# Hybrid trunk: x brought in by channels, 1/rms applied where the first half's products leave, stick values first with the decays, new instruction orders

## The chip, the cores and the metric

The kernel runs on the 8 cores of one Trainium2 chip. Every core runs the same program on its own window of tokens and writes 128 of the 1024 rows. The time is the device time of the slowest core in microseconds (us). Three runs of the kernel before gave 494.13, 493.17 and 495.18 us, median 494.13. The trace is of one profiled execution, on core 3, the slowest of it.

## The reference, cut to what matters

```python
def rms_norm(x, gain):
    y = x * lax.rsqrt(jnp.mean(x * x, axis=-1, keepdims=True) + EPS)
    return y * gain

h = rms_norm(x, norm1)                       # (1, 1024, 1024)
proj = h @ w_in                              # one combined input projection
(sb_q, sb_k, sb_v, dn_qkv, dn_z, dn_a, dn_b, hg_q, hg_f, hg_i, hg_g) = jnp.split(proj, idx, axis=-1)
sb_o = rms_norm(stick_breaking_attention(sb_q, sb_k, sb_v), sb_gain)
dn_qkv = silu(causal_depthwise_conv(dn_qkv, dn_conv))        # 4 taps
dn_g = -exp(dn_a_log) * softplus(dn_a + dn_dt_bias);  dn_beta = sigmoid(dn_b)
dn_o = rms_norm(gated_delta_rule(l2(q), l2(k), v, dn_g, dn_beta), dn_gain) * silu(dn_z)
hg_o = rms_norm(hgrn2_recurrence(silu(hg_q), hg_k, hg_i, log_f), hg_gain) * sigmoid(hg_g)
x = x + concat([sb_o, dn_o, hg_o]) @ w_out
x = x + (silu(h2 @ w_gate) * (h2 @ w_up)) @ w_down           # h2 = rms_norm(x, norm2)
return rms_norm(x, final_norm)
```

Since 1/rms is one number for each token, `h @ w` equals `((x * norm1) @ w)` with every token's row scaled by its 1/rms.

## The kernel before, in words

A core works on a window of 1024 tokens: half 0 is the first 512, half 1 the last 512, and only the last 128 tokens are its own. Products are called by kind, half and number. K, V, Q are keys, values and queries of the gated DeltaNet, SK, SV, SBQ those of stick-breaking attention, F, HI, HGQ, Z, G the gates and inputs of the recurrence, and AB the 8 columns from which decays and betas come. A product of kind K, V, SK or F is 24 matmuls of 512 columns (8 slices of the width, each three times: high by high, low by high, high by low, since fp32 is worked as a rounded high part and a rest). HI and SV are token by channel: two products a half, each 48 matmuls of 256 columns.

Each engine runs a list of instructions written by hand in the blocks `@block.sync`, `@block.gpsimd`, `@block.scalar`, `@block.vector` and `@block.tensor`. They meet in semaphores. Nothing reorders them: an instruction that waits holds all behind it on its engine. In short:

- SyncE (SP) issues the DMAs: rows of x, then one weight slot after another into a ring of NR = 4 slots (`ring_load`, L289 to L298), each when the product four slots back is done. In the same queue stand the round trips through memory of the decay rows (`store_decays`, `load_decays`) and of the 32x32 blocks (`store_blocks` to `load_inverses`).
- ScalarE (ACT) rounds each slot to its high part (`split_high`, L595), VectorE (DVE) subtracts for the low part (`split_low`, L469). The first four low parts are made on GpSimd (POOL).
- The norm is done by tiles of 128 tokens: ACT squares and sums (L575), takes the root (L576), DVE scales by 1/rms and gain (`norm_scaled`, L1015), PE transposes the tile to channels (`norm_turn`, L1487), ACT takes the high part (L589) and DVE the low part (`norm_low`, L1020).
- After a K or V product ACT copies it out and makes the first tap of the convolution (L607 with a scale), DVE the other three taps (`convolve`, L1063), ACT the sigmoid (L710), POOL the product with it (`swish`, L480).
- `key_key` on PE makes the keys' products by head (L1600, L1605), ACT squares them (`key_squares`), DVE makes the matrix `mt` (`scaled_keys`, L1088). When all four heads are through, the diagonal blocks go out and come back, and DVE inverts them by forward substitution, 31 steps of two instructions (`substitute`, L1108 and L1109). Then the inverses go out turned (`turned_inverses` on ACT, L719) and come back, and `level_32` (L1616, then L1622 and L1625), `level_64` on PE and `level_x32` (L1121) to `level_y64` on DVE build the larger inverses. They must be there before the recurrence of the half, `key_state`, `new_value`, `state_update`.

`product(e, name, (step, work), ...)` places other PE work after a slice of a product. Two banks of PSUM take the products in turn, so a product waits until the one before the last is taken out.

## Time and profile before

| what | us |
|---|---|
| median of 3 runs | 494.13 |
| the profiled execution's own time | 491.53 |
| its span from the first to the last instruction, core 3 | 489.8 |
| PE busy | 434.4 (89%) |
| DVE busy | 343.2 (70%) |
| ACT busy | 267.2 (55%) |
| POOL busy | 76.3 (16%) |
| spans of the eight cores | 478.7 to 489.8 |

An engine's busy time is a sum over its instructions; what it does not show is who waited for whom. For that the prediction uses the view by stretches of time, the groups of instructions by line, the chain of waits and the timeline of one engine. Times in these views count from the start of the span.

### The profile page before, as it was taken

How to read it: one execution, taken by the hardware profiler on the slowest of the kernel's cores; microseconds unless marked ns; L12 is line 12 of the kernel's file. 1: busy time of each engine (PE TensorE's matmuls, PEld its weight loads, DVE VectorE, ACT ScalarE, POOL GpSimd, SP SyncE). 2: the span in 40 equal slices, each digit the busy share in tenths (PEclk: the TensorE clock that was granted, in tenths of full speed). 3: DMA queues.
4: the chain of work that ended last, by engine and by line, in shares of the span. 5: the costliest groups of instructions: out<-in, count | busy, mean ns of one | idle time of the engine just before them, and what ended most of it. 6: DMA issues, size and time to landing. Idle time of an engine off the chain costs nothing.

```text
span 489.8 us, 7773 instructions; the slowest of 8 cores (478.7 to 489.8 us)
## 1 busy us (share of the span) xinstructions
PE 434.4 (89%) x3017; PEld 370.2 (76%) x3017; DVE 343.2 (70%) x585; ACT 267.2 (55%) x461; POOL 76.3 (16%) x90
## 2 busy tenths in 40 slices
PE   1798979999974998989999878899999899999994
PEld 1597868798943777877897658799874799998993
DVE  1788676588972556587589969535575799878984
ACT  3698765632742145485642375265434677577563
POOL 7262222050000012111140221105010100000000
PEclk9999998999988799999999989999999999999999
DMA  6821521335137011422434232059979999999701
GB/s 210 304 91 52 161 90 44 91 83 130 44 65 188 1 44 45 146 69 87 108 107 130 83 68 61 1 176 287 307 279 294 343 345 337 337 342 337 270 1 43
DMA packets 26804, 75.94 MB, mean 155 GB/s; under 512 B 13760, under 2 KB 13840, under 8 KB 22032
## 3 DMA queue, kind: packets, MB, share of 16 engines
q1 hardware_dynamic: 26768, 75.45, 49.2%
q8 instruction: 24, 0.39, 0.3%
q14 instruction: 12, 0.10, 0.1%
HBM read 73.33 MB, written 2.11 MB: 154 GB/s over the span
## 4 chain that ended last, share of the span: by engine, by line
PE 52%; DVE 23%; ACT 9%; DMA 9%; issue 5%; SPq 1%; POOL 0%; DVEq 0%; ACTq 0%
PE banks L1882 6%; PE banks L1884 5%; PE banks L1883 5%; PE banks L1516 4%; DVE pages L1109 4%; PE banks L1518 4%; PE banks L1517 4%; DVE area L1108 4%; DVE ring_l L469 3%; DMA ring_plain<-in_w_down 3%; DMA pages<-in_x 2%; DMA ring_plain<-in_w_channels 2%; PE banks L1868 2%; DVE area L1063 2%; PE banks L1667 2%
## 5 line engine op out<-in xcount | busy, mean ns | idle before, releaser
L1516 PE MATMUL banks<-act_h,ring_h 128*128 128x512 f32 (+1 forms) x200 | 82.9, 414 | 3.2 <-ACT area L646 2.4
L1517 PE MATMUL banks<-act_l,ring_h 128*128 128x512 f32 (+1 forms) x200 | 78.1, 391 | 0.0
L1518 PE MATMUL banks<-act_h,ring_l 128*128 128x512 f32 (+1 forms) x200 | 78.1, 391 | 0.0
L1063 DVE SCALAR_TENSOR_TENSOR area<-area 128x512 f32<-128x512 f32 (+1 forms) x60 | 40.7, 678 | 23.1 <-ACT area L607 21.6
L1516 PEld LDWEIGHTS banks<-act_h,ring_h 128*128 128x128 f32 x200 | 39.0, 195 | 12.5 <-issue 3.2
L1518 PEld LDWEIGHTS banks<-act_h,ring_l 128*128 128x128 f32 x200 | 38.6, 193 | 8.1
L469 DVE TENSOR_TENSOR ring_l<-ring_plain,ring_h 128x1024 fp32r<-128x1024 f32 x28 | 34.4, 1230 | 13.8 <-ACT ring_h L595 13.6
L1517 PEld LDWEIGHTS banks<-act_l,ring_h 128*128 128x128 f32 x200 | 39.0, 195 | 6.2
L1569 PE MATMUL banks<-ring_h,act_h 128*128 128x256 f32 x128 | 38.4, 300 | 3.4 <-ACT area L654 3.4
L595 ACT ACTIVATE ring_h<-ring_plain 128x1024 fp32r<-128x1024 f32 x32 | 33.8, 1058 | 12.8 <-DMA ring_plain<-in_w_channels 12.6
L1571 PE MATMUL banks<-ring_h,act_l 128*128 128x256 f32 x128 | 36.7, 287 | 0.0
L1570 PE MATMUL banks<-ring_l,act_h 128*128 128x256 f32 x128 | 36.7, 287 | 0.0
L1569 PEld LDWEIGHTS banks<-ring_h,act_h 128*128 128x128 f32 x128 | 25.0, 195 | 5.5 <-ACT area L654 3.8
L1109 DVE TENSOR_TENSOR pages<-pages,area 64x31 f32<-64x31 f32 (+15 forms) x62 | 27.5, 444 | 2.1
L1882 PE MATMUL banks<-pages_rounded 128*128 128x256 f32 x96 | 27.6, 287 | 0.0
L1883 PE MATMUL banks<-pages_rounded 128*128 128x256 f32 x96 | 27.1, 283 | 0.0
L1570 PEld LDWEIGHTS banks<-ring_l,act_h 128*128 128x128 f32 x128 | 25.0, 196 | 0.1
L1571 PEld LDWEIGHTS banks<-ring_h,act_l 128*128 128x128 f32 x128 | 25.0, 195 | 0.0
L480 POOL TENSOR_TENSOR act_plain<-area 128x512 f32<-128x512 f32 (+1 forms) x8 | 7.5, 936 | 110.1 <-ACT area L710 110.1
L1108 DVE TENSOR_TENSOR area<-pages 64x31 f32<-64x31 f32 (+15 forms) x62 | 22.6, 364 | 1.8
L710 ACT ACTIVATE area<-area 128x512 f32<-128x512 f32 (+1 forms) x20 | 11.4, 568 | 22.6 <-DVE area L1063 22.4
L1487 PE MATMUL banks<-area,pages 128*128 128x128 f32 x64 | 11.1, 330 | 13.8 <-POOL area L442 10.6
(338 smaller groups left out, 1128.4 us busy)
## 6 DMA issues: line engine op xcount, KB each, us to landing
ring_plain<-in_w_channels SPq DMA_DIRECT2D x28, 512.0 KB, 4.2
ring_plain<-in_w_tokens SPq DMA_DIRECT2D x18, 512.0 KB, 5.3
ring_plain<-in_w_down SPq DMA_DIRECT2D x6, 1024.0 KB, 11.6
pages<-in_w_up SPq DMA_DIRECT2D x5, 1024.0 KB, 17.1
act_plain<-in_w_gate SPq DMA_DIRECT2D x5, 1024.0 KB, 14.9
pages<-in_x SPq DMA_DIRECT2D x8, 512.0 KB, 8.9
act_plain<-in_w_out SPq DMA_DIRECT2D x2, 2048.0 KB, 17.6
pages<-in_w_gate SPq DMA_DIRECT2D x3, 1024.0 KB, 14.8
```

Source lines behind the costliest of these rows:

```text
L469: signal(e.tensor_tensor(whole_, ring_plain[:, 1, r % NR], ring_h[:, r % NR].bitcast(F32), ALU.subtract), "first_low" if r < NR else "ring ...
L1063: ins = e.scalar_tensor_tensor(out=dst, in0=raw[:, n % 2, tap:tap + width], scalar=cw[:, tap, ch:ch + 1], in1=dst, op0=ALU.mult, op1=ALU.add)
L1108: settle(e, e.tensor_tensor(tmp, column, row, ALU.mult), "dve_own")
L1109: ins = e.tensor_tensor(below, below, tmp, ALU.subtract)
L1516: e.matmul(to[:, cols], wh[:, k, :], act_h[:, half, k, cols], start=(k == 0), stop=False, skip_group_check=True)
L1517: e.matmul(to[:, cols], wh[:, k, :], act_l[:, half, k, cols], start=False, stop=False, skip_group_check=True)
L1518: mm = e.matmul(to[:, cols], wl[:, k, :], act_h[:, half, k, cols], start=False, stop=(k == KT - 1), skip_group_check=True)
L1569: e.matmul(part, act_h[:, th, k, cols], wh, start=(k == 0), stop=False)
L1570: e.matmul(part, act_h[:, th, k, cols], wl, start=False, stop=False)
L1571: mm = e.matmul(part, act_l[:, th, k, cols], wh, start=False, stop=(k == KT - 1))
L1882: e.matmul(dst, xh, wh, start=start, stop=False, skip_group_check=True)
L1883: e.matmul(dst, xl, wh, start=False, stop=False, skip_group_check=True)
```

## The change

What it does, part by part:

- x comes in twice: `x_turned` by channels (128 channels in the partitions, 512 tokens of a half in a row), four loads of 512 KB a half; the own rows still come late for the residual. PE's transposes are gone.
- In half 0 the gain alone is put on before the product (`x_high` on ACT, `x_low` on DVE). ACT squares x by pairs of slices (`square`), DVE adds the squares to one slice (`add_squares`), PE sums them over the channels (`token_sums`), ACT takes the root, DVE inverts it and spreads it on a diagonal (`inverse_root`), PE turns it into a row repeated over all partitions (`spread_rms`), DVE copies it to SBUF (`take_rows`). Each K, V, SK and F product of half 0 then leaves PSUM on DVE, times this row (`scale`), in place of a copy on ACT; ACT's first tap (`tap`) follows from SBUF.
- In half 1 x is normalised in place before the product (`normalise`, eight slices on DVE), then split (`y_high` on ACT, `y_low` on DVE). POOL copies out the own tokens.
- AB and SV are one: 264 columns, tile by tile of 128 tokens, first in each half. In half 0 they are worked with four banks side by side as the slices of x arrive (`first_values`). AB's own products, its transposes and w_ab are gone. SV of half 1 moves from behind SBQ to ahead of K of half 1.
- The turned inverses are a copy on DVE behind the substitution, no longer an ACT instruction. The small inputs are one load. The first two weight slots are issued from ACT's queue and split on DVE.
- The weights' slots of half 0 are all loaded before the inverses' round trip; before, the last ones stood behind it.

The core of the diff:

```diff
-    half_0 = [("AB", 0)] + keys + [("V", 0), ("SK", 0), ("V", 1), ("SK", 1), ("V", 2), ("V", 3), ("SV", 0), ("SV", 1),
-                                   ("F", 0), ("F", 1), ("HI", 0), ("HI", 1)]
+    values = [("SV", i) for i in range(HT)]
+    half_0 = values + keys + [("V", 0), ("SK", 0), ("V", 1), ("SK", 1), ("V", 2), ("V", 3), ("F", 0), ("F", 1), ("HI", 0), ("HI", 1)]
...
-                for kind, h, what in (("K", 2, "store decays"), ("K", 3, "load decays"), ("V", 2, "blocks"), ("F", 1, "inverses"), ("HI", 1, "")):
+                for kind, h, what in ((("K", 1, "store decays"), ("K", 2, "load decays"), ("V", 2, "blocks"), ("HI", 1, "inverses")),
+                                      (("K", 2, "store decays"), ("K", 3, "load decays"), ("V", 2, "blocks"), ("F", 1, "inverses"), ("HI", 1, "")))[th]:
...
+        def x_low(e, k):
+            e.wait_ge(sem("act_high"), k + 1)
+            signal(e.scalar_tensor_tensor(out=act_l[:, 0, k, :], in0=xT[0][:, k, :], scalar=gain_1[:, k:k + 1], in1=act_h[:, 0, k, :].bitcast(F32), op0=ALU.mult, op1=ALU.subtract), "act_low")
+        def normalise(e, k):
+            e.wait_ge(sem("rest_turned"), 4 * 16)
+            v = xT[1][:, k, :]
+            signal(e.scalar_tensor_tensor(out=v, in0=v, scalar=gain_1[:, k:k + 1], in1=rstd_rows[1], op0=ALU.mult, op1=ALU.mult), "normalised")
+        def add_squares(e, th, step):
+            sq = chunks[th]
+            if step < 2:
+                e.wait_ge(sem("squared"), 4 * th + 2 * step + 2)
+                ins = e.tensor_tensor(sq[2 * step], sq[2 * step], sq[2 * step + 1], ALU.add)
+            elif step == 2:
+                ins = e.tensor_tensor(sq[0], sq[0], sq[2], ALU.add)
+            else:
+                ins = e.tensor_tensor(sq[0][:, 0:HALF], sq[0][:, 0:HALF], sq[0][:, HALF:], ALU.add)
...
+        def scale(e, name):
+            e.wait_ge(sem("dense_done"), INDEX[name] + 1)
+            if kind in ("K", "V"):
+                wait(e, "tapped", n - 1)
+                e.tensor_tensor(tails[:, ch, :], src[:, HALF - 3:], rstd_rows[0][:, HALF - 3:], ALU.mult)
+                dst = raw[:, n % 2, 3:]
...
+            signal(e.tensor_tensor(dst, src, rstd_rows[0], ALU.mult), "scaled")
...
+                if i == B - 2:
+                    e.wait_ge(sem("sub"), th + 1)
+                    signal(e.tensor_copy(s_m[th][0:n, :].rearrange("p (c r) -> p r c", r=B), s_t[th][0:n, :].rearrange("p (r c) -> p r c", c=B)), "sub_t")
...
+            first_values(e)
+            token_sums(e, 0)
+            product(e, ("K", 0, 0), (4, lambda: spread_rms(e, 0)))
+            product(e, ("K", 0, 1), (6, lambda: decay_pe(e, 0)))
+            product(e, ("K", 0, 2))
+            product(e, ("K", 0, 3), (5, lambda: token_sums(e, 1)))
             product(e, ("V", 0, 0), (5, lambda: key_key(e, 0, 0)))
+            product(e, ("SK", 0, 0), (1, lambda: spread_rms(e, 1)), (7, lambda: key_key(e, 0, 1)))
+            product(e, ("V", 0, 1), (6, lambda: key_key(e, 0, 2)))
+            product(e, ("SK", 0, 1), (4, lambda: value_turn(e, 0, 0)), (6, lambda: key_key(e, 0, 3)))
...
+            for i in range(HT):
+                product(e, ("SV", 1, i))
```

How the orders move. On VectorE, between the last matrix `mt` of half 0 (L1088 before, L1157 after) and the first step of the substitution (L1108, after L1177), there stand before three convolution groups, weight splits (L469) and turned values (L1149):

```order
L1088 SCALAR_TENSOR_TENSOR pages<-banks,area,pages 128x128 x4
L469 TENSOR_TENSOR ring_l<-ring_plain,ring_h 128x1024
L1093 TENSOR_TENSOR area<-area 128x16
L1094 TENSOR_SCALAR area<-area 128x16
L1149 TENSOR_TENSOR pages<-banks,area 128x4x128
L1063 SCALAR_TENSOR_TENSOR area<-area 128x512 x3
L469 TENSOR_TENSOR ring_l<-ring_plain,ring_h 128x1024
L1149 TENSOR_TENSOR pages<-banks,area 128x4x128
L1063 SCALAR_TENSOR_TENSOR area<-area 128x512 x3
```

and after the change (L1084 and L1091 are `scale`, L1036 is `normalise`, L1132 the convolution, L474 the split, L1220 the turned values):

```order
L1220 TENSOR_TENSOR pages<-banks,area 128x4x128
L1084 TENSOR_TENSOR area<-banks,area 128x3
L1091 TENSOR_TENSOR area<-banks,area 128x512
L474 TENSOR_TENSOR ring_l<-ring_plain,ring_h 128x1024
L1036 SCALAR_TENSOR_TENSOR act_plain<-act_plain,area 128x512 x2
L1132 SCALAR_TENSOR_TENSOR area<-area 128x512 x3
L1220 TENSOR_TENSOR pages<-banks,area 128x4x128
L1036 SCALAR_TENSOR_TENSOR act_plain<-act_plain,area 128x512 x2
L1084 TENSOR_TENSOR area<-banks,area 128x3
L1091 TENSOR_TENSOR area<-banks,area 128x512
```

Between the same two convolutions there are now two scalings and four normalisations more.

In the K stage of half 0 on the same engine, from the second convolution to the fourth, the adds of half 1's squares (L1049, L1051, L1053) stand between K's convolutions, and PE's `token_sums(e, 1)` waits for the last of them:

```order
L1132 SCALAR_TENSOR_TENSOR area<-area 128x512 x3
L1049 TENSOR_TENSOR area<-area 128x1024
...
L1084 TENSOR_TENSOR area<-banks,area 128x3
L1091 TENSOR_TENSOR area<-banks,area 128x512
L474 TENSOR_TENSOR ring_l<-ring_plain,ring_h 128x1024
L1132 SCALAR_TENSOR_TENSOR area<-area 128x512 x3
L1049 TENSOR_TENSOR pages<-pages 128x1024
L1051 TENSOR_TENSOR area<-area,pages 128x1024
L1053 TENSOR_TENSOR area<-area 128x512
```

Before, the norm's scaling and low part (L1013, L1015, L1020) of the tiles of half 1 stood in these places.

On SyncE, around the inverses' round trip of half 0 (L330 to L343), before:

```order
L298 DMA ring_plain<-in_w_channels 128x1024 x2
L330 DMA blocks_t<-pages 64x1024
L332 DMA blocks_tt<-pages 64x1024
L340 DMA area<-blocks_t 32x16x32 x3
L343 DMA pages<-blocks_tt 32x16x32 x4
L298 DMA ring_plain<-in_w_channels 128x1024 x2
L370 DMA area<-in_mix_gain 128x1024
```

and after (L339 to L352):

```order
L308 DMA ring_plain<-in_w_sv 128x1056 x2
L308 DMA ring_plain<-in_w_channels 128x1024 x2
L339 DMA blocks_t<-area 64x1024
L341 DMA blocks_tt<-pages 64x1024
L349 DMA area<-blocks_t 32x16x32 x3
L352 DMA pages<-blocks_tt 32x16x32 x4
L380 DMA area<-in_mix_gain 128x1024
L308 DMA ring_plain<-in_w_channels 128x1024 x5
```

The two weight slots that stood behind the inverses now stand ahead of them, and the load of the mixing gains stands next behind.

## Rows read from the trace of the kernel before

**Rows 1.** Stretches: from:to, length; PE, PEld, DVE, ACT, POOL busy (count); clock, DMA, GB/s.
```profile
60.00:90.43 30.43, 27.55 (x133) 22.90 (x132) 18.80 (x40) 20.37 (x56) 6.01 (x6) 0.94 0.25 80
90.43:137.83 47.40, 46.27 (x300) 40.40 (x299) 39.76 (x83) 20.55 (x29) 6.67 (x3) 1.00 0.30 79
137.83:162.30 24.47, 13.46 (x193) 10.58 (x192) 10.00 (x11) 10.47 (x13) 0.00 (x0) 0.77 0.56 127
...
237.00:290.00 53.00, 48.23 (x266) 39.60 (x265) 45.92 (x86) 22.65 (x40) 12.19 (x7) 0.98 0.36 100
```

**Rows 2.** Chain of waits, 137 to 166 us: start us, us, what.
```profile
137.86 1.99 ACT pages L719
...
147.83 8.75 DMA ring_plain<-in_w_channels
```

**Rows 3.** PE's timeline: start us, us, instruction; in brackets idle time before it.
```profile
33.16 0.48 PE L1516 MATMUL banks<-act_h,ring_h 128*128 128x512 f32 x1
...
38.74 1.03 PE L1487 MATMUL banks<-area,pages 128*128 128x128 f32 x8
...
122.59 0.28 PE L1569 MATMUL banks<-ring_h,act_h 128*128 128x256 f32 x1
...
134.10 0.40 PE L1538 MATMUL banks<-act_h,ab_hl 128*16 128x512 f32 x1
...
150.64 1.60 PE L1616 MATMUL banks<-area,pages 32*32 32x32 f32 x64 [3.87 <-DMA pages<-blocks_tt]
...
160.40 0.25 PE L1622 MATMUL banks<-area,pages 32*32 32x32 f32 x1 [4.79 <-DVE area L1121]
```

**Rows 4.** DVE groups by form, 0 to 138 us: count, busy us, mean ns, idle before.
```profile
L1063 DVE SCALAR_TENSOR_TENSOR area<-area 128x512 f32<-128x512 f32 x24 | 18.0, 751 | 5.4 <-ACT area L607 4.8
L469 DVE TENSOR_TENSOR ring_l<-ring_plain,ring_h 128x1024 fp32r<-128x1024 f32 x14 | 17.3, 1242 | 1.3 <-ACT ring_h L595 1.2
L1015 DVE SCALAR_TENSOR_TENSOR pages<-pages,area 128x1024 f32<-128x1024 f32 x8 | 14.9, 1868 | 0.3
L1020 DVE TENSOR_TENSOR act_l<-banks,act_h 128x1024 fp32r<-128x1024 f32 x8 | 9.8, 1220 | 6.2 <-ACT act_h L589 6.2
L1149 DVE TENSOR_TENSOR pages<-banks,area 128x512 f32<-128x512 f32 x4 | 2.7, 685 | 0.0
```

**Rows 5.** PE groups, 0 to 140 us.
```profile
L1487 PE MATMUL banks<-area,pages 128*128 128x128 f32 x64 | 11.1, 330 | 13.8 <-POOL area L442 10.6 <-DVE pages L1015 3.3
L1538 PE MATMUL banks<-act_h,ab_hl 128*16 128x256 f32 (+1 forms) x24 | 7.7, 339 | 0.0
```

**Rows 6.** ACT's timeline, 0 to 70 us.
```profile
5.47 1.06 ACT L575 ACTIVATE pages<-pages 128x1024 f32<-128x1024 f32 x1 [3.16 <-DMA pages<-in_x]
...
65.89 1.91 ACT L689 ACTIVATE pages<-pages 128x2048 f32<-128x2048 f32 x1 [2.85 <-DVE pages L1023]
```

**Rows 7.** DVE's timeline, 85 to 170 us.
```profile
89.39 1.13 DVE L1088 SCALAR_TENSOR_TENSOR pages<-banks,area,pages 128x128 f32<-128x128 f32 x4
...
105.48 3.56 DVE L1109 TENSOR_TENSOR pages<-pages,area 64x31 f32<-64x31 f32 x1
...
167.80 1.23 DVE L1138 COPY area<-banks 64x1024 f32<-64x1024 f32 x1 [3.34 <-PE banks L1633]
```

**Rows 8.** POOL's timeline, 100 to 110 us.
```profile
105.36 3.62 POOL L487 TENSOR_TENSOR pages<-pages,area 128x2048 f32<-128x2048 f32 x1
```

**Rows 9.** DVE's timeline, 235 to 300 us.
```profile
235.65 1.13 DVE L1088 SCALAR_TENSOR_TENSOR pages<-banks,area,pages 128x128 f32<-128x128 f32 x4
...
288.62 1.23 DVE L469 TENSOR_TENSOR ring_l<-ring_plain,ring_h 128x1024 fp32r<-128x1024 f32 x1
```

**Rows 10.** PE's timeline, 285 to 320 us.
```profile
297.43 0.63 PE L1726 MATMUL banks<-area,act_plain 128*128 128x128 f32 x4 [1.47 <-ACT act_plain L768]
...
302.64 1.20 PE L1616 MATMUL banks<-area,pages 32*32 32x32 f32 x64
...
314.59 2.08 PE L1633 MATMUL banks<-area,pages 64*64 64x64 f32 x32 [1.62 <-DVE pages L1116]
```

625 lines of the change are left out of this document (342 added, 283 removed).

## The prediction, made before the changed kernel ran

> **What bounds the kernel now.** I read the busy time by stretch first. From 90.4 to 137.8 us PE works 46.3 of 47.4 us and DVE 39.8: both nearly full, DVE close behind. From 137.8 to 162.3 us PE works 13.5 of 24.5 us at a granted clock of 0.77, DVE 10.0, ACT 10.5, while the DMA share is 0.56: here nobody works and transfers are awaited [rows 1]. From 237 to 290 us DVE works 45.9 of 53 us [rows 1]. The chain of waits then names what holds the stretch at 138 us: ACT turns the inverses (1.99 us), they go out and come back, and behind their seven loads in SyncE's queue comes a weight slot that takes 8.75 us to land [rows 2]. PE's timeline shows the two waits: 3.87 us before L1616 at 150.64 and 4.79 us before L1622 at 160.40 [rows 3]. So there are two paces. PE sets it where products run, and the DVE chain (last `mt`, 31 steps of substitution, round trip, `level_32`) sets it at the end of each half. A change is worth what it does to the slower of the two at those points.
>
> **What the change takes off PE.** The 64 transposes of x go: 11.1 us busy, in eights of 1.04 us busy or less where they stand in the flow [rows 3, 5]. AB goes: 24 matmuls of 512 columns pass in 38.74 - 33.16 = 5.6 us [rows 3], so half 1's sixteen in 3.7 us, and half 0's in about the same; L1538 alone has 7.7 us busy, overlapped with its partner [rows 5]. In its place the SV matmuls grow from 256 to 264 columns: 96 of them took 134.10 - 122.59 = 11.5 us [rows 3], so +0.35 us a half. Added are two sets of column sums and two spreadings, with no row of their own; four 128-column matmuls and one of 512 columns of other kinds here lie between 0.3 and 1.1 us, so 1 to 3 us together. PE is left with about 11 us less. SV of half 1 (11.9 us) moves from behind SBQ to ahead of K of half 1, where PE waits now. If PE alone set the pace, that would be the end of it: see the second rival.
>
> **What it puts on DVE.** Off: eight `norm_scaled` (14.9 us, a third of it waiting: mean 1868 ns, where the low part of the same size takes 1220) and eight `norm_low` (9.8 us) [rows 4], with small parts 26 us. On, by durations of like shape: 12 `scale` at 0.69 us plus 12 tails of three columns at about 0.17, 10.2 us; `x_low` and `normalise`, 16 of 0.68 us, 10.9; `y_low` 4 of 1.22, 4.9; adding squares 2 x (3 x 1.2 + 0.7), 8.6; two splits more at the start, 2.5; rows and diagonals 3.1; the turned inverses, once a half [rows 4]. Up to the end of half 0's substitution three weight splits more fall due, 3.7 us. Sum +43, less 26: **17 us more DVE work before the chain's first end**, and ACT gets about as much less.
>
> **Half 0.** I lay each engine's list down with durations from rows, each instruction after its wait.
>
> Start: the first rows of x land at 5.4 us [rows 6]. Four chunks and two slots of 0.5 MB each are needed, about 3.1 MB; with half a megabyte landing every 1.7 us, my estimate, they are all there at 13. ACT has 8 x 0.5 (high parts), 2 x 1.0, 4 x 1.0 (squares), DVE 8 x 0.68, 2 x 1.25: the last low part comes at 17.4. PE's 96 matmuls start at 9.2, the first dozen at half pace as I assume, and end at 22.7. K(0,0) ends at 29.6 (before: just ahead of 33.16 [rows 3]), with the values already done.
>
> K stage: DVE gets the spread row at 28.4. Until the squares of half 1 are summed it has `scale` 3 x 0.9, splits 4 x 1.2, convolutions 3 x 2.3, decays 2.0 and adds 4.3: 20.8 us, so not before 49.2. ACT stands in the loop (`scale`, then tap, then convolve, then sigmoid, with squares between), which adds 5: 54.2. PE reaches `token_sums(e, 1)` at 46, so **it waits 8 us** (3 at the least).
>
> V stage: first `mt` needs apart (3.5), the root, key squares, the spans' exponential (1.91 [rows 6]) and a split: 73.1 against 72.0 before. Then 7.4, 11.5 and 5.7 us to the next three against about 6.2 each, because `take_rows`, four `normalise`, four `scale` stand between, and the third waits for PE's `key_key` to end SK(0,1) before DVE may scale it. Last `mt`: 97.7 against 90.5 [rows 7], **7.2 later**.
>
> Substitution: before, from 90.4 to 137.8 us DVE was busy 39.8 us [rows 1], and 41.7 with the first split; now `scale` of V2, V3, F0, F1 adds 3.1, four `normalise` 2.8, `y_low` 4.9: 52.5 us, plus 1.7 of waits for PE and 1.3 beside POOL. It ends at **153, against 137.8**. The same work with no wait at all from the start would end at 133.5: that is the other bound.
>
> Round trip: from the last step (137.8) to L1616 (150.64) it took 12.8 us [rows 2, 3]. The turned copy is now on DVE. Nothing here shows that copy; ACT's took 1.99 [rows 2], DVE's of the same size out of PSUM 1.23 [rows 7]; I take 1.23, so 12.1. PE comes to `level_32` at about 151 and waits 14 us, to 165. From there to L1622 only 1.6 us and nine matmuls remain, 3.4 us at a clock like the 0.77 of that stretch [rows 1]; before it was 9.8 us, because the slot stood behind the round trip. That saves 4.8 us: 170.3 against 160.4, **9.9 later**. One cold start of PE instead of two gives back 1.4, the missing turn of AB and DVE's small parts 0.5: 8.
>
> For that copy the Trainium skill, "VectorE: DVE Perf Modes", in its perf-mode tier table, gives fp32 copies within SBUF two elements a cycle; as an estimate from its figures the copy would be 0.7 us, half a microsecond better than I take, and nothing here shows it.
>
> **Half 1.** From 162 us to the last `mt` PE sets the pace, and its work is the same. Then PE has 11.5 us less (SV gone), but DVE is the slower: from the last `mt` (ends 236.7) to the split that HI waits for (ends 289.8) are 53.1 us [rows 9], 45.9 of 53 busy [rows 1]. Two splits (2.4) go, the copy (1.2) comes: 51.9. From that split to `level_32` 12.8 us [rows 9, 10], of which PE's 1.47 wait for ACT goes. So `level_32` comes 2.7 us nearer to the last `mt`, not 11.5. The wait of 1.62 us for DVE at 314.59 [rows 10] goes too. Together -4.3. The feed-forward part after 345 us is not touched.
>
> **Sum.** 8 - 4.3 = +3.7 us against the profiled execution, 491.53 (span 489.8), so 495.2. That execution lies 2.6 us below the median of the runs, 494.13, so for the median I say 497.8, rounded to 497.5. A measurement of this kernel tells about 0.5% from no change, 2.5 us.
>
> **The port of DVE and POOL.** The first subtraction of the substitution, 64x31, took 3.56 us where the steps around it take 0.2 to 0.4, while POOL scaled the keys for 3.62 us [rows 7, 8]: DVE stood. After the change that POOL instruction falls beside `y_low` and costs the same, which is in the 41.7.
> The Trainium skill, "SBUF — State Buffer", under "Who interferes with whom", says that a DVE instruction with two inputs in SBUF and a GpSimd one that reads SBUF exclude one another for the whole instruction. The trace agrees with that in the row of 3.56 us. By that rule a DVE without slack pays for each of POOL's.
>
> **Rivals.**
> 1. *DVE catches up* (0.26). My schedule has DVE idle some 30 us up to 153. For it: in 60 to 90 us DVE works only 18.8 of 30.4 [rows 1], and the new work may fill the holes and let the loops with ACT run ahead. If half of what lies between my two bounds goes, the substitution ends at 143: -10, 487.5. Against it: the waits are in the code, one after another.
> 2. *PE sets the pace after all* (0.14). If the chain ends near 134 to 138, `level_32` comes by 148, about 3 before, L1622 11 before: 13 less in half 0 and up to 4 in half 1, 478. For it: PE's 11 us and the 8.75 us slot moved forward. Against it: DVE's 52.5 us behind the last `mt`.
> 3. *DVE pays for each POOL instruction* (0.12), slower. In half 0 POOL has eight products of 512 columns, by its 3.62 us for 2048 columns [rows 8] about 0.9 to 1.3 us each; before, DVE had holes for them. If each holds a full DVE, up to 10 us come on top: 507.5. It decides from four of them on.
> 4. *The moves only trade places* (0.06): what the start wins, the later end gives back, 494. The start does what it says, the weights' slot is hidden anyway.
>
> **How the numbers follow.** My forecast has 0.42: 497.5, own range 493 to 503, of which 0.12 lies within 0.5% and 0.30 slower. Faster is 0.26 + 0.14 = 0.40. Within 0.5% is 0.12 + 0.06 = 0.18. Slower is 0.30 + 0.12 = 0.42. The ends of half 0's chain, 133.5 and 163, give 478 to 507.5; the range 480 to 507 leaves under 2 in 10 out.
>
> **What would show it.** Right: a PE wait of 3 to 9 us in the fourth K product; DVE over 90% busy in the 50 us before the last substitution step, which ends after 148; no PE work for over 10 us before the first L1616's successor; no long wait for a weight slot after it; in half 1 PE waiting for DVE in F and HI. Wrong: if the substitution of half 0 ends before 143 us the result is faster and my waits of DVE for ACT were too long; if PE's first product starts after 12 us, the start is mis-sized; if the last `mt` of half 1 is not as much later as the first L1616, the middle is not PE's.

## The result, and the profile after

| | kernel before | changed kernel | forecast |
|---|---|---|---|
| median time, us | 494.65 (4 runs) | 521.26 (4 runs, 519.71 to 522.09) | 497.5 (480 to 507) |
| ratio to before, 95% interval | 1 | 1.0561 (1.0513 to 1.0609) | |
| profiled execution, us (span of core 3) | 491.53 (489.8) | 519.71 (518.0) | 495.2 |
| PE, DVE, ACT busy, us | 434.4, 343.2, 267.2 | 439.3, 367.5, 259.9 | |

The direction, which I had thought hardly likelier than faster (0.42 against 0.40), came true, the size did not: the profiled execution took 24.5 us more than forecast, and the median lies outside the range. In some executions of any kernel here the cores of one die run at a lower clock throughout; such executions and such cores are left out of all times and differences below. The time is that of the slowest core. Three of the eight cores (span, mean granted clock of TensorE):

```profile
core 3: 518.0 us, clock 0.932
core 4: 506.8 us, clock 0.950
core 5: 517.7 us, clock 0.929
```

Cores 3 and 5 need 11 us more than core 4 for the same program. The kernel before had the same spread, 478.7 to 489.8 us, so the slowest core did not fall further behind; what changed is where the spread arises. On core 3 3.8 us of it now lie ahead of half 0's 64-row level, 2.9 in half 1 and 4.5 behind it, and the last two go with the clock. The loss that all cores share is ahead of them: in the middle of the cores half 0's 64-row level comes at 187.5 us and not at 162.4. I take it first. The stretches of core 3, same columns as [rows 1]:

```profile
64.40:105.70 41.30, 35.17 (x150) 28.08 (x150) 28.45 (x50) 18.98 (x42) 9.79 (x7) 0.87 0.16 52
105.70:166.20 60.50, 51.10 (x314) 45.51 (x315) 54.02 (x104) 27.06 (x45) 10.16 (x5) 0.97 0.25 71
...
288.00:328.00 40.00, 33.41 (x136) 24.61 (x138) 33.17 (x56) 16.89 (x31) 11.86 (x7) 0.67 0.22 52
```

From 105.7 to 166.2 us DVE works 54.0 of 60.5 us, where it worked 39.8 of 47.4 [rows 1]: now it is DVE that is full, as forecast. From 288 to 328 us the new thing is the clock, 0.67, where 237 to 290 us before had 0.98 [rows 1]; on the other cores too it stands at 0.50 for 17 to 21 us in the 55 us ahead of half 1's 64-row level, where the kernel before has 3.4. Single waits, from PE's timeline (start, duration, instruction, in brackets idle time ahead):

```profile
16.11 0.56 PE L1693 MATMUL banks<-ring_h,act_h 128*128 128x264 f32 x1 [16.11 <-DVE ring_l L474]
31.18 1.05 PE L1593 MATMUL banks<-area,pages 128*128 128x1 f32 x8 [0.98 <-DVE pages L1053]
64.36 1.87 PE L1593 MATMUL banks<-area 128*128 128x1 f32 x8 [9.57 <-DVE area L1053]
...
177.38 1.92 PE L1731 MATMUL banks<-area,pages 32*32 32x32 f32 x64 [5.45 <-DMA pages<-blocks_tt]
183.36 0.26 PE L1737 MATMUL banks<-area,pages 32*32 32x32 f32 x1
...
288.81 1.12 PE L1844 MATMUL banks<-area,act_plain 128*128 128x128 f32 x4 [6.11 <-POOL act_plain L507]
304.27 0.47 PE L1673 MATMUL banks<-ring_h,act_h 128*128 128x256 f32 x1
...
311.82 0.58 PE L1673 MATMUL banks<-ring_h,act_h 128*128 128x256 f32 x1 [5.78 <-DVE ring_l L474]
340.11 2.32 PE L1748 MATMUL banks<-area,pages 64*64 64x64 f32 x32 [1.83 <-DVE pages L1187]
```

L1731, L1737 and L1748 are the successors of L1616, L1622 and L1633 [rows 3, 10]; the rows from 304.27 and 311.82 are the first and the thirteenth matmul of HI of half 1. The first value product starts at 16.11, not 9.2, and the reason stands on ScalarE, which waits for a load of 32 KB:

```profile
12.36 1.33 ACT L595 ACTIVATE act_h<-pages,area 128x512 fp32r<-128x512 f32 x2 [8.65 <-DMA area<-in_small]
```

DVE's first and last scaled keys (`mt`) of half 0, and its copy of the inverses behind the substitution:

```profile
84.97 1.13 DVE L1157 SCALAR_TENSOR_TENSOR pages<-banks,area,pages 128x128 f32<-128x128 f32 x4
...
110.34 1.13 DVE L1157 SCALAR_TENSOR_TENSOR pages<-banks,area,pages 128x128 f32<-128x128 f32 x4
...
166.25 1.13 DVE L1182 COPY pages<-area 64x1024 f32<-64x1024 f32 x1
```

Piece by piece, on core 3 (where the forecast was made) and in the middle of the eight cores (median of the same difference read from each core's timeline). A piece ends where the named instruction starts, for DVE's row, the `mt` and the substitution where it ends:

| piece, us | before, core 3 | forecast | after, core 3 | before / after, middle |
|---|---|---|---|---|
| DVE has the spread 1/rms row of half 0 | none | 28.4 | 37.4 | none / 36.5 |
| from there to PE's column sums of half 1 | none | 25.8 | 27.0 | none / 27.0 |
| from there to the first `mt` | none | 18.9 | 21.7 | none / 22.0 |
| first to last `mt` | 18.5 | 24.6 | 25.4 | 18.0 / 25.4 |
| last `mt` to the end of the substitution | 47.3 | 55.3 | 54.7 | 47.3 / 54.7 |
| from there to the first 32-row level | 12.8 | 12.1 | 11.2 | 12.4 / 10.5 |
| from there to the first 64-row level (L1633, L1748) | 15.0 | 8.7 | 10.0 | 12.3 / 9.7 |
| from there to that of half 1 | 148.9 | 144.6 | 152.8 | 150.3 / 150.1 |
| from there to PE's last product | 169.2 | 169.2 | 171.9 | 167.6 / 167.5 |

The last two rows tell the story: in the middle of the cores half 1 and the end are what they were, not 4.3 us less; on core 3 they are 3.9 and 2.7 us more. Everything ahead is 21.7 us late at the 64-row level (187.34 against 165.68), of which I had forecast 8.

### The profile page after: what moved, and what is told of

Read it like the earlier page. It is cut to its first block, busy times and chain, and to the rows that moved or that the text cites. A ratio compares the mean times of both kernels' runs of the same rounds, so it can differ in the third digit from the quotient of the medians.

```text
span 518.0 us, 7530 instructions; the slowest of 8 cores (506.8 to 518.0 us)
## 1 busy us (share of the span) xinstructions
PE 439.3 (85%) x2892; PEld 372.2 (72%) x2892; DVE 367.5 (71%) x614; ACT 259.9 (50%) x440; POOL 77.5 (15%) x88
## 4 chain that ended last, share of the span: by engine, by line
PE 50%; DVE 30%; ACT 8%; DMA 5%; issue 4%; SPq 1%; DVEq 0%; ACTq 0%
PE banks L1985 6%; PE banks L1986 6%; PE banks L1987 6%; DVE area L1177 4%; DVE ring_l L474 4%; DVE area L1132 4%; PE banks L1626 4%; PE banks L1628 3%; PE banks L1627 3%; DMA area<-in_small 2%; DVE area L1178 2%; DVE pages L1178 2%; DVE area L1274 2%; PE banks L1971 2%; PE banks L1642 2%
## 5 line engine op out<-in xcount | busy, mean ns | idle before, releaser
L1626 PE MATMUL banks<-act_h,ring_h 128*128 128x512 f32 x192 | 83.4, 434 | 0.0
L1628 PE MATMUL banks<-act_h,ring_l 128*128 128x512 f32 x192 | 78.1, 407 | 0.0
L1627 PE MATMUL banks<-act_l,ring_h 128*128 128x512 f32 x192 | 78.0, 406 | 0.0
L1132 DVE SCALAR_TENSOR_TENSOR area<-area 128x512 f32<-128x512 f32 (+1 forms) x60 | 40.7, 678 | 19.3 <-ACT area L616 17.9
L474 DVE TENSOR_TENSOR ring_l<-ring_plain,ring_h 128x1024 fp32r<-128x1024 f32 (+1 forms) x30 | 39.6, 1328 | 10.5 <-ACT ring_h L606 10.3
L606 ACT ACTIVATE ring_h<-ring_plain 128x1024 fp32r<-128x1024 f32 (+1 forms) x32 | 33.6, 1056 | 11.5 <-DMA ring_plain<-in_w_channels 11.4
L718 ACT ACTIVATE area<-area 128x512 f32<-128x512 f32 (+1 forms) x20 | 11.3, 566 | 36.1 <-DVE area L1132 36.1
L1673 PE MATMUL banks<-ring_h,act_h 128*128 128x256 f32 x64 | 21.4, 335 | 9.0 <-DVE ring_l L474 7.2
L1986 PE MATMUL banks<-pages_rounded 128*128 128x256 f32 x96 | 27.9, 290 | 0.0
L1693 PE MATMUL banks<-ring_h,act_h 128*128 128x264 f32 x32 | 10.2, 320 | 16.1 <-DVE ring_l L474 16.1
L1673 PEld LDWEIGHTS banks<-ring_h,act_h 128*128 128x128 f32 x64 | 13.7, 214 | 12.1 <-DVE ring_l L474 7.7
L1644 PE MATMUL banks<-ring_plain,area 128*128 128x256 f32 x80 | 21.6, 407 | 0.0
L1674 PE MATMUL banks<-ring_l,act_h 128*128 128x256 f32 x64 | 19.6, 306 | 0.0
L1675 PE MATMUL banks<-ring_h,act_l 128*128 128x256 f32 x64 | 19.6, 306 | 0.0
L1985 PEld LDWEIGHTS banks<-pages_rounded 128*128 128x128 f32 x96 | 19.0, 198 | 0.4 <-issue 0.2
L1986 PEld LDWEIGHTS banks<-pages_rounded 128*128 128x128 f32 x96 | 19.0, 198 | 0.2
```

The source lines that it names most:

```text
L474: signal(e.tensor_tensor(ring_l[slot], ring_plain[:, 1][slot], ring_h[slot].bitcast(F32), ALU.subtract), "first_low" if 2 <= r < NR else " ...
L606: signal(e.activation(ring_h[slot], ring_plain[:, 1][slot], ACT.Copy), "ring_high")
L1132: ins = e.scalar_tensor_tensor(out=dst, in0=raw[:, n % 2, tap:tap + width], scalar=cw[:, tap, ch:ch + 1], in1=dst, op0=ALU.mult, op1=ALU.add)
L1626: e.matmul(to[:, cols], wh[:, k, :], act_h[:, half, k, cols], start=(k == 0), stop=False, skip_group_check=True)
L1627: e.matmul(to[:, cols], wh[:, k, :], act_l[:, half, k, cols], start=False, stop=False, skip_group_check=True)
L1628: mm = e.matmul(to[:, cols], wl[:, k, :], act_h[:, half, k, cols], start=False, stop=(k == KT - 1), skip_group_check=True)
```

## Experiments

They ran in four sets (e1 to e4, e5 to e8, e9 to e11, e12 to e14), each on one chip beside the kernel before, whose median was 492.3 to 492.8 us in all four, against 494.65 beside the changed kernel. Ratios are to the kernel before of the same set. Where a kernel has few times I read the milestones of the eight cores. "Middle" is the median of the eight cores of the profiled execution.

### The start: e1, e2

```diff
+            e.dma_start(small, a["small"]).then_inc(sem("small_loaded"), 16)
             ring_load(e, 0)
-            e.dma_start(small, a["small"]).then_inc(sem("small_loaded"), 16)
             ring_load(e, 1)
```

> The changed kernel with one order changed: the 32 KB load of the gains and constants is issued ahead of the first value weights on ScalarE's queue, not behind them. In the changed kernel's profile the first high part of x waits 8.65 us for it, until 12.36, and PE's first product starts at 16.11. Theory (the queue gives up its loads in order, and the start then sets everything up to the end of the first half): the small load lands before 6 us, the first high part comes when the first chunk of x is there, at about 8.7, PE starts at about 12.4, and the whole run ends about as much earlier: 3.7 us off the changed kernel's 521.3, about 517.5. Rival (the first 3 MB limit the start by their bandwidth, whatever their order): PE starts within 1 us of 16.1 and the time stays within 1 us of 521. Second rival (DVE has slack behind the start): PE starts earlier, but the first turned inverses come back at 177.4 as before and the time stays.

e2 adds, on POOL and DVE:

```diff
-            for r in range(2, NR):
-                split_low(e, r)
...
             add_squares(e, 0, 3)
+            split_low(e, 2)
+            split_low(e, 3)
```

> As the run before it, and the low parts of weight slots 2 and 3 (6.43 us on POOL, 24.15 to 30.6) go to DVE, behind the sum of the squares of half 0. In the changed kernel two of DVE's additions beside them took 3.30 and 2.76 us where the same sizes take 1.22 and 0.69. Theory (POOL's subtraction holds DVE's two-input ones): these two fall to about 1.2 and 0.7 us, and the column sums no longer wait for DVE but for PE's own 14 us of value products, at about 26.5 instead of 31.2; 4.7 us off the changed kernel, about 516.5, of which 1 us is more than the small load alone gives. Rival (they were long for another reason, or nothing hangs on them): no more than the small load alone gives.

Measured: with e1 PE starts at 14.4 in the middle of the cores (15.2 in the changed kernel), the milestones of half 0 lie 0.6 to 1.4 us earlier, and its one time is 519.2 us. The small load was not the limit. ScalarE on core 0 of e1:

```profile
7.18 1.33 ACT L595 ACTIVATE act_h<-pages,area 128x512 fp32r<-128x512 f32 x2 [3.46 <-DMA area<-in_small]
12.31 1.08 ACT L606 ACTIVATE ring_h<-ring_plain 128x1056 fp32r<-128x1056 f32 x1 [3.79 <-DMA ring_plain<-in_w_sv]
```

The small load now lets it go at 7.18, and the next thing it waits for, until 12.31, is the value weights (0.5 MB in ScalarE's queue, beside four chunks of x in SyncE's). My first theory missed its 3.7 us; what is late next I had not asked. The rival has a part in it too: from 8 to 14 us the DMA engines of the changed kernel's core 3 are full, at 290 to 296 GB/s.

e2: two additions beside POOL in the changed kernel, DVE's timeline of core 3, and POOL's:

```profile
25.03 3.30 DVE L1051 TENSOR_TENSOR pages<-pages 128x1024 f32<-128x1024 f32 x1
28.36 2.76 DVE L1053 TENSOR_TENSOR pages<-pages 128x512 f32<-128x512 f32 x1
```
```profile
24.15 6.43 POOL L474 TENSOR_TENSOR ring_l<-ring_plain,ring_h 128x1024 fp32r<-128x1024 f32 x2 [13.11 <-ACT ring_h L606]
```

The same two in e2, core 1, where POOL no longer subtracts:

```profile
23.05 1.23 DVE L1049 TENSOR_TENSOR pages<-pages 128x1024 f32<-128x1024 f32 x1
24.31 0.69 DVE L1051 TENSOR_TENSOR pages<-pages 128x512 f32<-128x512 f32 x1
```

So POOL's split held DVE for 4.1 us. The Trainium skill, "SBUF — State Buffer", "Who interferes with whom", has the two exclude one another when DVE reads both inputs from SBUF and GpSimd reads SBUF too; the trace agrees, with 3.30 against 1.23 us for one addition. The squares are added at 25.2 (29.4 in e1), but PE's sums come at 27.9, only 1.5 earlier: PE's own value products, some 14 us, now end last. From the sums on, half 0 is 1.9 to 2.6 us earlier than in the changed kernel. No time is given for e2; the milestones stand for it.

### The sums PE waits for: e3, e4

```diff
-            product(e, ("K", 0, 3), (5, lambda: token_sums(e, 1)))
+            product(e, ("K", 0, 3))
-            product(e, ("SK", 0, 0), (1, lambda: spread_rms(e, 1)), (7, ...
-            product(e, ("V", 0, 1), (6, ...
+            product(e, ("SK", 0, 0), (3, lambda: token_sums(e, 1)), (7, ...
+            product(e, ("V", 0, 1), (1, lambda: spread_rms(e, 1)), (6, ...
```

ScalarE's root and DVE's inverse root move behind them.

> The changed kernel with the column sums of half 1's squares moved from the fourth K product to the first stick key product, and its root, its diagonal and its spreading moved behind them in the same order. In the changed kernel PE waits 9.57 us for these sums at 64.36, and DVE then 4.73 us for PE's first V product at 69.04. Theory (that wait starves DVE, which sets the end of the half): the first V product ends some 8 us earlier, DVE's wait of 4.73 goes, the last keys' scaled products of half 0 (ending at 111.5) and all behind them come 4 to 5 us earlier, about 516.5. Rival (DVE's own work is the limit and the wait is covered): the idle time goes elsewhere and the time stays within 1 us of 521. The summing itself stays where it is on DVE.

> Both together: small load first, slots 2 and 3 split on DVE, half 1's column sums later. If start and sums are links of one chain their gains add: 9 to 10 us, about 511.5, and the first turned inverses come back at about 168 instead of 177.4. If one hides the other: the larger of the two alone, 516. In both cases above 500, because DVE's own new work (17 us by the forecast) stays.

| middle of the cores | changed | e3 | e4 |
|---|---|---|---|
| first `mt` | 85.9 | 78.6 | 76.4 |
| last `mt` | 111.4 | 107.2 | 104.7 |
| first 32-row level | 176.6 | 172.8 | 170.6 |
| 64-row level of half 1 | 337.9 | 334.0 | 331.1 |
| time | 521.3 | 517.8 | 515.2 |
| ratio to before, interval | 1.0561 | 1.0518 (1.0493 to 1.0543) | 1.0466 (1.0406 to 1.0525) |

PE's wait of 9.6 us cost 7.3 us at the first `mt` and 4.2 at the last, where part is met by waits that were there anyway; from then on little is lost or won: 3.9 at the 64-row level of half 1. At the last `mt` the start's 2.5 and the sums' 4.2 add up to 6.7: links of one chain. That holds for the milestones. The times stand on two executions each, and the intervals of e3 and e4 overlap that of the changed kernel (1.0513 to 1.0609), so by the time alone neither is told from it; part of the reason is what e9 is about. The expectation names the wait of 4.73 us as one for the first V product. DVE's row at 69.04 is the scaling of the fourth K product:

```profile
69.04 0.16 DVE L1084 TENSOR_TENSOR area<-banks,area 128x3 f32<-128x3 f32 x1 [4.73 <-PE banks L1628]
```

The sums stand inside that product, two slices before its end, so PE's wait held up its last six matmuls. It held them up twice: PE's clock was at 0.50 from 58.5 to 72.1 us on core 3.

### DVE's own work: e5

```diff
-            v = xT[1][:, k, :]
+            v = xT[1][:, k, 0:1]
```

> The changed kernel with the eight products that apply the gains and 1/rms to half 1's x cut to one column each (0.68 us each, 5.5 us of DVE's work, left out: half 1 is computed from unscaled x). Theory (DVE's own work sets half 0 from the first key products to the end of the substitution): first turned inverses back 4 to 5.5 us earlier than 176.6 (middle of the cores), and the run about 5 us shorter than the changed kernel. Rival (in that stretch DVE waits for ACT and PE in 3.9, 3.4, 2.4 and 1.6 us holes, so taking work out only makes these longer): the last keys' scaled products come at most 2 us earlier, the run at most 2 us shorter.

The eight cut products still take 0.2 us each. The last `mt` comes 2.2 us earlier, the end of the substitution 3.4, and so the first 32-row level 3.4 (173.2 against 176.6). Neither theory holds alone. Four of the eight lie between the first and the last `mt`: DVE is busy 2.0 us less there (18.1 in place of 20.1) and the piece is 1.6 us shorter. Four lie against the substitution: DVE is busy 2.9 us less (47.9 in place of 50.8), the piece is 1.3 us shorter, and DVE's waits in it grow by the rest (core 0). So the work counts nearly in full in the V stage, and by half against the substitution. The time, 520.2, ratio 1.0544 (1.0484 to 1.0604), is not told from the changed kernel's: the long ends that e9 is about stood on five cores, not three.

### The slots and the copy, in the kernel before: e6, e7

```diff
-   for kind, h, what in (..., ("V", 2, "blocks"), ("F", 1, "inverses"), ("HI", 1, "")):
+   for kind, h, what in ((..., ("V", 2, "blocks"), ("HI", 1, "inverses")),
+                         (..., ("V", 2, "blocks"), ("F", 1, "inverses"), ("HI", 1, "")))[th]:
```

> The kernel before with one thing of the change: in half 0 SyncE's queue takes the weight slots freed by HI ahead of the round trip of the inverses, not behind. In the forecast this was worth 4.8 us in half 0, because the slot behind the round trip is what PE waits for 4.79 us at 160.40. Theory: the second level of the inverse (165.7 on the slowest core, 162.4 in the middle of the cores) comes 4 to 5 us earlier, the run 4 us shorter, 488 to 489 against 492.3. Rival (the 1 MB of weights now shares the engines with the 0.5 MB of the inverses and delays them): the first inverses come back 2 to 3 us later than 149.8, and the run gains 1 to 2 us.

> As the run before it, and the turned copy of the inverses is made by DVE at the end of the substitution, not by ACT. ACT's copy took 1.98 us in half 0 of the kernel before, DVE's 1.13 in half 0 of the changed kernel. Theory: 0.8 us more off half 0; in half 1 DVE has no slack from the last keys to HI's split, so the copy (1.05) costs 0.5 to 1 there and nothing is left: the same time as with the slots alone, within 1 us. Rival: ACT's copy had a queue behind it that now moves up, 2 us more in half 1.

e6: from the first 32-row to the first 64-row level 8.5 us in place of 12.3 (middle), and no delay of the round trip: 12.0 against 12.4 from the end of the last step. The 64-row level comes 5.7 us earlier, part of it from other starts of that execution, and the run is faster by 0.8%: 488.8, ratio 0.9923 (0.9869 to 0.9977). The edit gives 3.8 us in the middle of the cores; on core 3 the piece is 8.7 us in place of 15.0, just what the forecast says with its 4.8 for the slot and 1.4 for the clock.

e7: half 0 as expected (from the end of the last step to the 32-row level 11.1 us), but in half 1 that piece grew from 17.6 to 20.4 us: the copy, 1.1 us on DVE, cost 2.8 there. DVE's split of HI's second slot comes 0.9 us later, and PE now waits for it, where in e6 it had waited for ACT's take-out behind ACT's copy. The rest goes with the clock: around HI it is at 0.50 for 10.2 to 13.7 us on all eight cores, in e6 for 3.4. And all eight cores took 171.7 to 174.0 us from the last 64-row level to PE's end, where e6 has 167.3 on most. Together 492.8, ratio 1.0015 (0.9973 to 1.0058): no gain is left of e6's.

### The clock: e8, e9, e10, e13

> The changed kernel with 20, 22 and 22 products of 512 columns (0.21 us each at the full clock) whose results are overwritten, put on PE ahead of three of its waits: before the first inverses (5.45 us on core 3), before the stick weights (6.11) and before HI of half 1 (5.78). Theory (PE falls to 1.2 GHz after these waits, and that is the loss of half 1): the granted clock of 289 to 300 us, 0.50 to 0.70 on the eight cores, and of 312 to 330, 0.65 on core 3, rises to 0.9 or more; the second first-level product of half 1 comes 2 us earlier in the middle of the cores and up to 4 on the slowest, the run 3 to 4 us shorter. Rival (the clock has another reason, or PE at half speed was still ahead of DVE): the time stays or grows by the fillers that don't fit into the waits.

e8 did not do what its expectation says. The second filler stands behind the wait for the stick weights, not in it. PE's timeline of core 3, the wait as long as ever, then the 22 products, the first of them at half speed:

```profile
289.54 1.12 PE L1851 MATMUL banks<-area,act_plain 128*128 128x128 f32 x4 [6.11 <-POOL act_plain L507]
...
297.53 5.88 PE L1687 MATMUL banks<-act_h 128*128 128x512 f32 x22
```

So the clock of that stretch stayed at 0.50 and the theory was not tested there. Ahead of HI the filler did take the wait's place, and behind it no core falls to 0.50 up to the 64-row level, where the changed kernel has 6.8 to 13.7 us. Still nothing was gained: no core is at 70.7 us from the last `mt` of half 1 to its 32-row level (two are at 69.1 and 69.4), but the middle went from 66.5 to 67.7, half 0 needs 1.5 us more from its 32-row to its 64-row level, and all cores have long ends of 170.7 to 173.5. Its time is 525.1 us, of two executions. A filler that is not wholly inside a wait costs its length at whatever clock there is. The wait at 340.11 had no filler, and the long ends lie behind it. Two cores of the changed kernel in the same stretch, core 3, then core 4 (columns as above):

```profile
340.00:350.00 10.00, 9.89 (x77) 9.65 (x78) 1.29 (x2) 3.82 (x7) 0.00 (x0) 0.66 0.19 70
...
340.00:350.00 10.00, 10.00 (x103) 9.93 (x102) 4.88 (x12) 5.30 (x14) 0.46 (x1) 1.00 0.55 181
```

Behind the wait of 1.83 us core 3's granted clock is 0.66, so PE ran at its lower level, 1.2 GHz, for two thirds of the stretch, and it got through 77 products where core 4 got through 103. In e6 one core shows it without any other difference. Core 3 of e6, the level in PE's timeline and the stretch around it, then the same two of core 0:

```profile
311.04 3.35 PE L1634 MATMUL banks<-area,pages 64*64 64x64 f32 x32 [1.62 <-DVE pages L1117]
```
```profile
310.00:320.00 10.00, 8.96 (x58) 8.85 (x59) 2.20 (x3) 2.26 (x3) 0.04 (x1) 0.57 0.13 43
```

```profile
303.89 2.07 PE L1634 MATMUL banks<-area,pages 64*64 64x64 f32 x32 [1.61 <-DVE pages L1117]
```
```profile
303.00:313.00 10.00, 9.11 (x107) 8.85 (x108) 3.00 (x4) 3.70 (x7) 0.00 (x0) 1.00 0.29 105
```

The same wait, and the mean granted clock of the stretch is 0.57 on one core and 1.00 on the other: core 3's falls to 0.50 for 10.3 us, beginning 0.4 us after the level, and again for 3.4 us some 75 us later, core 0's at neither place. So e9 fills it with work that stood behind it, e10 with products that are thrown away:

```diff
-  (6, lambda: level_64(e, 1, 0)), (6, lambda: weigh(e, 4))
+  (6, lambda: weigh(e, 4)), (6, lambda: level_64(e, 1, 0))                          e9
+  (6, lambda: warm(e, ("Q", 1, 0), 6)), (6, lambda: level_64(e, 1, 0)), (6, ...     e10
```

> The kernel before with the weight slots ahead of the inverses, and one more order changed: PE weighs the stick values of block 4 (8 small products, 1.1 us) ahead of the first 64-row level of half 1, not behind it; there PE waited 1.62 us for DVE in the kernel before. From that level to PE's end, cores take 167.3 to 167.5 us or 169 to 173.5; on the long ones PE's granted clock is 0.5 to 0.7 in the 10 us behind that wait. Theory (the wait lets the clock fall on some cores): 167.5 or less on all eight cores, and the slowest core, which is the time, 3 to 5 us earlier than with the slots alone: 484 to 486 against 492.3 of the kernel before. Rival (the clock falls from something else, the whole chip's load): cores with 169 to 173.5 remain, and the time stays at 488 to 489.

> The kernel before with the weight slots ahead, and six products of 512 columns whose results are overwritten (0.21 us each, 1.3 us) in the same wait in place of the swap. Theory: as with the swap, since only PE's being busy counts: 167.5 us on all cores, 484 to 486. Rival: the fall has to do with what runs there, not with the wait; cores with 169 to 173.5 remain. If this one is 1 us worse than the swap but without long cores, fillers cost their time and the swap doesn't.

From the last 64-row level to PE's last product, us, all eight cores of the profiled execution:

| kernel | cores |
|---|---|
| before | 167.3 to 169.4 |
| changed | 167.5 on five, 171.9, 173.5, 173.5 |
| e6 slots | 167.3 to 167.8 on seven, 173.3 |
| e7 slots and copy | 171.7 to 174.0 on all |
| e9 slots and swap | 167.4 to 167.7 on six; two left out |
| e10 slots and filler | 167.3 to 168.4 on all |
| e11 all mended | 166.6 to 167.7 on five, 169.7 on three |
| e12 as e10, with the copy in half 0 | 167.3 to 168.8 on all |
| e13 filler | 167.3 to 168.4 on all |
| e14 changed, ScalarE's copy in half 1 | 167.5 on one, 171.9 to 173.5 on seven |

Core 3 of e10, the level, and the stretch behind it:

```profile
307.76 2.07 PE L1641 MATMUL banks<-area,pages 64*64 64x64 f32 x32 [0.23 <-DVE pages L1117]
```
```profile
307.00:317.00 10.00, 9.77 (x111) 9.09 (x110) 2.99 (x4) 3.70 (x7) 0.00 (x0) 1.00 0.29 107
```

e9: 485.3 us, ratio 0.9844 (0.9800 to 0.9888). e10: 484.0 us, ratio 0.9836 (0.9779 to 0.9893). The times are what the theory says, and real work does as well as filler; two cores of e10 still need 168.4 us, not 167.5. One profile would not carry this, as without a filler too most cores have no long end (none in the kernel before, one of eight in e6). The clocks of all executions do: the lowest mean clock among the eight cores is 0.979 or 0.980 in all four of e10, and 0.970 to 0.974 in six of seven of e6, 0.938 in the seventh.

> The kernel before with the six filler products alone. In its profile the slowest core needs 169.2 us behind that level where most need 167.3 to 167.6. Theory: 1 to 2 us off 492.3, so that of the 8 us of slots and filler together most is the slots'. Rival (they work only together, because the later phase decides whether the clock falls): no gain alone.

e13: 488.4 us, ratio 0.9924 (0.9884 to 0.9963), 4 us and not 1 to 2. So slots and filler give about 4 us each and their gains add, and the rival is out. The profiled execution from which I had the estimate had no core over 169.4; other executions of the kernel before must have had longer ends, since the time is that of the slowest core. This is inferred. What speaks for it is the lowest mean clock among the eight cores, 0.960 to 0.969 in the eight executions of the kernel before in that set and 0.965 to 0.976 in the six of e13.

### All mended, and the best version: e11, e12

e11 also puts the first loads into SyncE's queue in the order of their use (constants, value weights 0, chunks 0 and 1, value weights 1, chunks 2 and 3), and both engines split the weights ahead of the first chunk.

> The changed kernel with all that was found: its first loads in one queue in the order of their use (constants, first value weights, x's first two chunks, second weights, the rest), DVE's and ScalarE's first splits in that order too, slots 2 and 3 split on DVE, half 1's sums later, block 4 weighed ahead of the level. Theory: the first value product starts at 10 to 11 us instead of 14.4, the sums of half 0 are at 24 to 25 instead of 28, so the milestones of half 0 come 3 to 4 us before those of the run with small load, splits and sums (level of 64 rows at 181.0, middle of the cores), and the end behind half 1 is 167.5 on all cores: 503 to 506 in all. It stays 10 us above the kernel before, because 7 us in the V stage and 7 in the substitution are DVE's new work. Rival (the loads are limited by bandwidth alone): the first product starts earlier but the eighth low part of x does not, and the sums stay at 28: 509.

Measured: PE starts at 12.1 in the middle (10.2 to 13.1), sums at 25.8, the 64-row level at 178.9, 509.2 us, ratio 1.0354 (1.0291 to 1.0417). ScalarE and PE of e11, core 5:

```profile
6.99 1.08 ACT L609 ACTIVATE ring_h<-ring_plain 128x1056 fp32r<-128x1056 f32 x1 [4.67 <-DMA ring_plain<-in_w_sv]
```
```profile
10.15 0.59 PE L1695 MATMUL banks<-ring_h,act_h 128*128 128x264 f32 x1 [10.15 <-DVE act_l L1030]
```

The value weights are there at 6.99, not 12.31. The Trainium skill, "DMA: Bandwidth & Descriptors", "Queues, rings and completion order", says that SyncE and ScalarE each own one ring on each of the same DMA engines, on which descriptors are taken in order; the trace agrees, with 12.31 us beside x in the other queue and 6.99 ahead of it in the same. PE's start gained 2.4 us beyond e4, some two thirds of what I expected; the rest of the 3 MB still has to land. Three cores still needed 70.7 us from the last `mt` of half 1 to the 32-row level; the time was 3 us above the upper end of my 503 to 506. With the swap PE's wait ahead of the level is 0.98 us here, and three cores still fell to 0.50 behind it, for 6.8 us.

> The kernel before with weight slots ahead of the inverses, six filler products ahead of half 1's first 64-row level, and DVE's turned copy in half 0 alone. With the copy in both halves, half 0 gained 0.9 us from the last step to the first-level product (12.4 to 11.5, middle of the cores) and half 1 lost 2.8. Theory: the 0.9 is kept and nothing is lost in half 1: 483 us, 1 us under slots and filler. Rival (the round trip varies by more from core to core, 11.7 to 18.0 us, and the slowest core sets the time): no difference from 484.

e12: 485.9 us, ratio 0.9859 (0.9816 to 0.9903), no better than e10: from the end of the last step to the 32-row level it won 0.5 us (11.1 against 11.6 in e10; e6, with the same half 0, has 12.0), and from there to the 64-row level it lost 1 (9.4 against 8.4). The fastest version is e10, faster than both kernels: the kernel before with one queue's order changed in half 0 and six filler products; e9 does the same without filler, within the intervals.

### Half 1 of the changed kernel: e14

```diff
-                    signal(e.tensor_copy(s_m[th]...), "sub_t")          # both halves
+                    if th == 0:
+                        signal(e.tensor_copy(s_m[th]...), "sub_t")
...
             weights(e, 1)
+            turned_inverses(e, 1)
             unit_act(e, ("F", 1, 1))
```

> The changed kernel with the turned copy of half 1's inverses back on ScalarE; half 0's stays on DVE. Theory (in half 1 DVE has no slack between the last keys and HI's split, and PE at half the clock behind that wait pays double): from the last scaled keys to the first-level product 64 to 65 us in place of 66.5 in the middle of the cores, no core at 70.7, the run 2 to 4 us shorter. Rival (in the changed kernel the stick weights' wait of 6.1 us, ahead of it, is what lets the clock fall): at most 1 us in the middle, cores at 70.7 remain.

From the last `mt` to the 32-row level 65.6 us in place of 66.5, and no core at 70.7, but three at 66.9 to 67.0. The copy cost the changed kernel 0.9 us in the middle, not the 2.8 of e7 and less than the 1.5 to 2.5 I gave it, which is what the rival said. That no core was at 70.7 decides little: in the seven profiles of the changed kernel and its variants e1 to e5 and e11, none to three of the eight cores are there. Seven cores had long ends of 171.9 to 173.5, and the time stayed: 519.6, ratio 1.0561 (1.0506 to 1.0617).

## Why the prediction was wrong, point by point

**The start** is the first step that failed. "Four chunks and two slots ... are all there at 13" took the bytes and a rate; nothing in it asked in which order the two queues deliver. The first product needs a chunk, the value weights and the constants. ACT waited for the constants until 12.36, PE began at 16.11 and not at 9.2, and DVE had the 1/rms row at 37.4 and not at 28.4: 9.0 of the 24.5 us. I had written that a start after 12 us would show the start to be mis-sized, and so it did. e11 got 3.1 us of PE's start back by order alone. In the 9.0 are also POOL's split in front of the sums, 1.5 us on the path (e2), and PE's 14.1 us for the values, which I had at 13.5; what remains was not taken apart.

**K stage:** 27.0 against 25.8, right but for 1.2 us.

**The first `mt`:** I had PE wait 8 us for the sums (it waited 9.57) and DVE need 18.9 us from there; it took 21.7 on core 3. The term left out is PE: after its own wait it still had to finish the fourth K product, at a clock of 0.50, and DVE waited 4.73 us for that. The wait was not only 8 us of PE's slack but 4.2 us of the chain (e3).

**V stage and substitution** came out as forecast: 24.6 and 55.3 against 25.4 and 54.7. Each is 7 us longer than before. Against the substitution e5 gives back 1.3 us of 2.9, so there not all of it is DVE's own work. Rival 1 is out: DVE did not catch up. Rival 2 is out too: the chain over DVE and the round trip set half 0's end. Rival 4 is out by the time.

**DVE's new work** was sized at 17 us up to the end of half 0's substitution. Its items add up to 45 and not to 43, which makes 19, and on core 3 DVE was busy 121.0 us up to there in place of 97.1: 23.9. Of the difference 4.1 us are the additions beside POOL's split, for which the prediction had no term.

**PE's slack** was not there. The forecast has PE at `level_32` at 151 and then 14 us of waiting. It came there at 171.9 and waited 5.45. Between 75 and 172 us it had waited some 16 us in pieces of 0.6 to 3.4, 12 of them for DVE. So my sign "no PE work for over 10 us" ahead of the first inverses failed. Of the others, PE's wait in the fourth K product (9.57) lies a little above the 3 to 9, DVE was busy 47.5 of the 50 us before the last step, no slot was awaited, and in half 1 PE waited for DVE in HI (5.78), in F mostly for POOL (6.11).

**Round trip, slots:** 11.2 against 12.1, then 10.0 against 8.7 to the 64-row level. The wait for the slot is gone, as e6 shows alone, where it is worth 3.8 us in the middle. The copy took 1.13 us, near the 1.23 that I took and above the estimate of 0.7 beside it.

**The port (rival 3)** exists, twice: at the start (4.1 us on DVE), and in the substitution, where a split took 4.03 us beside POOL's key scaling. DVE's timeline, and POOL's:

```profile
133.41 4.03 DVE L474 TENSOR_TENSOR ring_l<-ring_plain,ring_h 128x1024 fp32r<-128x1024 f32 x1
```
```profile
131.76 4.59 POOL L492 TENSOR_TENSOR pages<-pages,area 128x2048 f32<-128x2048 f32 x1
```

But the substitution as a whole came out as forecast, so it was no further loss there, and the rival's 10 us were not in it.

**Half 1** is the second failure: 144.6 us forecast between the 64-row levels, 152.8 on core 3. Of the 4.3 us that I let go, almost none came in the middle of the cores (150.1 against 150.3). The forecast took DVE's split that ends at 289.8 for what HI waits for. PE's timeline of the kernel before has HI begin ahead of it, behind a wait of 3.37 us for ACT's take-out, which stands behind ACT's copy of the inverses, and PE does not wait at that split:

```profile
287.70 0.58 PE L1569 MATMUL banks<-ring_h,act_h 128*128 128x256 f32 x1 [3.37 <-ACT area L654]
```

In the changed kernel HI begins at 304.27 and then stands 5.78 us for the split of its second slot, which ends 54.5 us after the last `mt`, not 51.9. The two splits that went (2.4 us) left a hole that DVE spent waiting, and POOL's lock stayed as it was:

```profile
280.52 1.23 DVE L474 TENSOR_TENSOR ring_l<-ring_plain,ring_h 128x1024 fp32r<-128x1024 f32 x1 [2.29 <-ACT ring_h L606]
...
291.60 3.71 DVE L1177 TENSOR_TENSOR area<-pages 64x255 f32<-64x255 f32 x1
```

PE's wait of 1.62 us ahead of the 64-row level, which I had let go with it, stayed too, at 1.83. From HI's split to the 32-row level it took 12.0 us in the middle and 16.2 on core 3, against 11.3 forecast: on core 3 PE's clock was at 0.50 from 311.0 to 324.7, 13.7 us, on the other seven for 6.8.

**The end** is the third: I said it was not touched, and its instructions are not. But it opens behind that wait, and on three of the eight cores PE then ran at half speed for 6.8 to 10.3 us, and their ends are 4.4 to 6.0 us longer. As the slowest core is the time, this counts in full though most cores are free of it. On the profiled core it was 2.7 against the same end before. The prediction had no term for the clock behind a wait in half 1; it knew only "one cold start of PE instead of two". It took the trace of one core, and in the profile before no core shows such an end.

Together, on core 3: 13.7 us up to half 0's 64-row level, 8.2 in half 1, 2.7 behind it, which is the 24.5 but for rounding. Open stays why one core's clock falls behind a given wait and its neighbour's does not, and what drew the long ends onto seven or eight cores in e7 and e14.
